# A two-block layer on one core: features-first stick attention, joined down rows, and steps put in another order

### What is the reference?

```python
# block 1
h = rms_norm(x, norm_mix)
u = h @ w_in                                   # lru_x, lru_g, q, k, v, 512 columns each
xc = causal_depthwise_conv(lru_x, conv_w, conv_b)
r, i = sigmoid(blockdiag(xc, w_rg) + b_rg), sigmoid(blockdiag(xc, w_ig) + b_ig)
log_a = -8 * r * softplus(-lam)
hl = scan(exp(log_a), sqrt(-expm1(2 * log_a)) * i * xc)
y_lru = gelu(lru_g) * hl
y_att = stick_breaking_attention(q, k, v)      # 8 heads of 64, causal, blocks of 128 queries
y = concat(rms_norm(y_lru, norm_lru_out), rms_norm(y_att, norm_att_out))
x = x + y @ w_out
gu = rms_norm(x, norm_ffn) @ w_ffn_in          # 2 x 2816 columns
x = x + (silu(gu[..., :2816]) * gu[..., 2816:]) @ w_ffn_out
x = rms_norm(x, norm_final)
# block 2
merged = sum(gates * branch_projections)       # neighbourhood, grouped-query, memory attention
x = layer_norm(alpha * x + merged @ w_out2)
gate, idx = top_k(softmax(x @ w_router), 64)   # 16 experts take 64 tokens each
ye = (silu(xs @ w_g) * (xs @ w_u)) @ w_down    # width 1024
x = layer_norm(alpha * x + scatter(gate * ye))
```

### What does the change do?

The stick's value product takes the values as weights and gives features first; its output is split at once into YAH and YAL, scaled by the norm's gain, and the norm's factor per token is applied when the product with w_out is added to X. A one-column product sums the squares of each turn. The recurrence's norm factor goes the same way. The convolution is made in two halves, the second unit of lru_g comes behind the decay, and the decay's constants are made early. The projections of the second half of the heads are filler in half units, and both first-half products with w_out are filler. The feed-forward's second product waits for four tiles of its input only, where before it waited for all. The norms of block 1 go tile by tile, and the gain of the last one is fetched behind the stick turns. The split of the merged branches is made in three steps, two of them ahead of the last units. Each partition's two down rows become neighbours in memory (8 KB in one piece), and the transposes of the hidden rows read every second column. A sixth expert tile is fetched once.

```diff
-    SC = at("SC", 92, [P, 2, S + 1])
-    RBC = at("RBC", 88.5, [P, S])
-    MSK = at("MSK", 205.5, [P, S])
+    SC = at("SC", 201.5, [P, 2, S + 1])
+    MSK = at("MSK", 205.5625, [P, S])
+    SQ = at("SQ", 80, [P, P])
+    YAL = at("YAL", 88.5, [P, 4, S], F32R)
...
-    ONCE = {n: at(f"ONCE{n}", kb, [P, 2048]) for n, kb in ((6, 36), (7, 44), (10, 197.5), (11, 181.5), (12, 189.5))}
+    ONCE = {n: at(f"ONCE{n}", kb, [P, 2048]) for n, kb in ((6, 36), (7, 44), (8, 56), (10, 197.5), (11, 181.5), (12, 189.5))}
     QT = at("QT", R0 + 16, [P, 4, S])
     KTT = at("KTT", R0 + 24, [P, 4, S])
     VT = at("VT", R0 + 32, [P, TT, 512])
-    YT = at("YT", R0 + 40, [P, TT, 512])
+    YAH = at("YAH", R0 + 40, [P, 4, S], F32R)
...
-        steps = TT if "ready" in kw else 1
-        return add("rms", dict(sd=steps, rc=steps, nrm=TT), src=src, dst=dst, d=d, grow=grow, kw=kw)
+        return add("rms", dict(sd=TT, rc=TT, nrm=TT), src=src, dst=dst, d=d, grow=grow, kw=kw)
...
-            mine[i].o = add("O", dict(pv=1, o=1, ohi=int(kind != "stick")), a=mine[i])
+            mine[i].o = add("O", dict(pv=1, o=1, ohi=1, sq=int(kind == "stick")), a=mine[i])
...
+            lxu = plan[-1]
             tx(MEMT, MH, ML, KT, 2, landed=(mem_in, 16))
-    lxu = plan[-1]
-    conv = add("conv", dict(conv=1), after=lxu)
-    for j in range(2):
-        unit(win, 512 + UC * j, KT, "F", "copy", dst=lambda r, j=j: LG[:, 2 * j + r, :])
-    lgu = plan[-1]
-    add("lgate", dict(gmm=8, sig=8), after=lgu)
-
-    def queries(j):
-        return unit(win, 1024 + UC * j, KT, "F", "scaled", dst=lambda r: QT[:, 2 * j + r, :], scale=0.125)
-
-    def keys(j):
-        return unit(win, 1536 + UC * j, KT, "F", "copy", dst=lambda r: KTT[:, 2 * j + r, :])
-
-    def vals(j):
-        return unit(win, 2048 + UC * j, KT, "T", "copy", dst=lambda r: VT[:, 2 * r:2 * r + 2, UC * j:UC * j + UC])
-
-    qkv = []
+            add("conv", dict(conv=1), after=lxu, half=0)
+            add("lprep", dict(lexp=1, lgl=1))
+    add("conv", dict(conv=1), after=plan[-1], half=1)
+
+    def lg(j):
+        return unit(win, 512 + UC * j, KT, "F", "copy", dst=lambda r: LG[:, 2 * j + r, :])
+
+    lg(0)
+    add("lgate", dict(gmm=8, sig=8))
+    add("ahead", {}, u=len(units))
+    add("ldecay", dict(lt=1, lm2=1))
+    lgu = lg(1)
+
+    def made(args, kw, now):
+        return unit(*args, **kw) if now else (args, kw)
+
+    def queries(j, now=True):
+        return made((win, 1024 + UC * j, KT, "F", "scaled"), dict(dst=lambda r: QT[:, 2 * j + r, :], scale=0.125), now)
+
+    def keys(j, now=True):
+        return made((win, 1536 + UC * j, KT, "F", "copy"), dict(dst=lambda r: KTT[:, 2 * j + r, :]), now)
+
+    def vals(j, now=True):
+        return made((win, 2048 + UC * j, KT, "T", "copy"),
+                    dict(dst=lambda r: VT[:, 2 * r:2 * r + 2, UC * j:UC * j + UC]), now)
+
+    qkv, keyed = [], []
     queries(0)
-    add("ldecay", dict(lexp=1, lgl=1, lt=1, lm2=1), after=lgu)
-    keys(0)
     add("lroot", dict(lsq=2, lin=1), after=lgu)
-    add("lscan", dict(lrec=1), after=lgu)
+    add("lscan", dict(lrec=1))
+    keyed.append(keys(0))
     qkv.append(vals(0))
     add("sigset", {})
 
     def norm_sum():
-        st = add("lnorm", dict(res=1, evA=1, yn=1), after=qkv[1], who=["act"], r0=len(results))
+        st = add("lnorm", dict(res=1, evA=1, lrs=1), after=qkv[1], who=["act"], r0=len(results))
         take_banks(st)
 
     def out_half(j, h):
-        return unit(w_out[0], 512 * j, 4, "wide", "accX", src=("xl", "xa")[h], row0=512 * h)
-
-    fill = {0: [lambda: queries(1)], 2: [lambda: keys(1)], 4: [lambda: qkv.append(vals(1))],
-            6: [lambda: add("lsquare", dict(ysq=1), after=qkv[1])], 7: [norm_sum],
-            9: [lambda: add("lsplit", dict(yhi=4, ylo=4), after=qkv[1])], 10: [memk(0)], 12: [memk(1)],
-            14: [lambda: out_half(0, 0)]}
-    last = attention("stick", 4, 4, fill, lambda i: qkv[i // 8])
-    rms(YT, YT, 512, after=last)
-    out_half(1, 0)
-    tx(YT, XH[:, 4:8], XL[:, 4:8], 4, TT, scale=V_GATT, feeds="xa")
+        return unit(w_out[0], 512 * j, 4, "wide", "accX", src=("xl", "ya")[h], row0=512 * h, part=h)
+
+    def halves(part):
+        return in_two(*part[0], **part[1])
+
+    q1, k1, v1 = (halves(f(1, False)) for f in (queries, keys, vals))
+    fill = {0: [q1[0]], 1: [q1[1]], 2: [k1[0]], 3: [lambda: keyed.append(k1[1]())], 4: [v1[0]],
+            5: [lambda: qkv.append(v1[1]())], 6: [lambda: add("lsquare", dict(ysq=1), after=qkv[1]), memk(0)],
+            7: [lambda: add("lsum", dict(ysm=1))],
+            8: [norm_sum, lambda: add("lsplit", dict(yhi=4, ylo=4), after=qkv[1])], 9: [memk(1)],
+            11: [lambda: out_half(0, 0)], 13: [lambda: out_half(1, 0)]}
+    stick_last = attention("stick", 4, 4, fill, lambda i: qkv[i // 8])
+    add("asum", dict(ass=1, asq=1, arc=1, rat=1), after=stick_last)
+    add("gains", {})
...
+                     later=max(0, nf - k0 - 4))
...
+    def msplit(f0, n):
+        add("msplit", dict(ms_hi=n, ms_lo=n), n0=f0, n=n)
+
+    for f, j in ((branch, 0), (branch, 1), (gate, 2), (gate, 3), (branch, 2), (branch, 3)):
         whole(f(2, j))
         if f is branch and j == 0:
             add("reload", {})
+        if f is gate and j == 3:
+            msplit(0, 4)
+        if f is branch and j >= 2:
+            msplit(2 * j, 2)
     y_done = (na_last, gl, ml)
-    add("msplit", dict(ms_hi=KT, ms_lo=KT), after=plan[-1])
+    mix_first = len(units)
     for k0 in (0, 4):
         for j in range(2):
-            unit(w_out2[0], 512 * j, 4, "wide", "accX" if k0 else "mixX", k0=k0, row0=P * k0)
+            unit(w_out2[0], 512 * j, 4, "wide", "accX" if k0 else "mixX", k0=k0, row0=P * k0,
+                 later=KT - k0 - 4)
...
+        if a.att == "stick":
+            q = slice(a.qt[0] * P, a.qt[0] * P + P)
+            return PV[:, 0:P], YAH[:, a.h, q], YAL[:, a.h, q]
...
-    dn_v = w_down[0].rearrange("e (i k p) d -> p (e i) k d", k=2, p=P)
+    dn_v = w_down[0].rearrange("e (i p k) d -> p (e i) (k d)", k=2, p=P)
...
-                    T.matmul(HB[:, 0:CAP], SG[:, 0:P], ident[0:CAP, 0:CAP], start=True, stop=True)
+                    T.matmul(HB[:, 0:CAP], SG[:, 0:2 * P:2], ident[0:CAP, 0:CAP], start=True, stop=True)
                     for f in range(1, KT):
-                        ins = T.transpose(HB[:, CAP * f:CAP * f + CAP], SG[:, f * P:f * P + P], ident[0:CAP, 0:CAP])
+                        c = slice(f // 2 * 2 * P + f % 2, f // 2 * 2 * P + 2 * P, 2)
+                        ins = T.transpose(HB[:, CAP * f:CAP * f + CAP], SG[:, c], ident[0:CAP, 0:CAP])
...
-            if st is fin:
-                wait(pool, "evD", st.at)
+            if st.kind == "gains":
+                wait(pool, "qk", st.at)
                 pool.dma_start(GFIN[:, :], rows[0].partition_broadcast(P)).then_inc(rows_in, 16)
...
+                if st is fin:
+                    act.preload_act_table_set("sqrt_and_others")
                 for t in range(TT):
-                    if st.src is YT:
-                        wait(act, "o", st.at)
-                    else:
-                        wait(act, "evD", st.at, TT - 1 - t)
-                    if st.dst is YT:
-                        dump = PB[:, t // 2, t % 2, :]
-                    else:
-                        dump = (XN[:, t, :] if t == TT - 1 else
-                                (PB[:, t, :, :] if t < 2 else PT[:, :, :]).rearrange("p a b -> p (a b)"))
-                    ins = A(dump, st.src[:, t, :], ACT.Square, accum_out=ST[:, t:t + 1])
-                link(ins)
-                A(ST[:, 4:8], ST[:, 0:4], ACT.Sqrt, scale=1.0 / st.d, bias=eps6).then_inc(s["sd"], 1)
+                    wait(act, "evD", st.at, TT - 1 - t)
+                    dump = (XN[:, t, :] if t == TT - 1 else
+                            (PB[:, t, :, :] if t < 2 else PT[:, :, :]).rearrange("p a b -> p (a b)"))
+                    link(A(dump, st.src[:, t, :], ACT.Square, accum_out=ST[:, t:t + 1]))
+                    A(ST[:, 4 + t:5 + t], ST[:, t:t + 1], ACT.Sqrt, scale=1.0 / st.d, bias=eps6).then_inc(s["sd"], 1)
...
-                A(RBC[:, :], LIN[lin_of[st.r0]][:, :], ACT.Sqrt, scale=1.0 / 512, bias=eps6).then_inc(s["evA"], 1)
+                A(ST[:, 32:36], LIN[lin_of[st.r0]][:, 0:TT], ACT.Sqrt, scale=1.0 / 512, bias=eps6).then_inc(s["evA"], 1)
                 act.preload_act_table_set("sigmoid_and_others")
             elif k == "lsplit":
-                act.wait_ge(s["yn"], 1)
+                wait(act, "res", st.after.end)
...
+            elif k == "asum":
+                act.wait_ge(s["asq"], 1)
+                A(ST[:, 36:40], ST[:, 124:128], ACT.Sqrt, scale=1.0 / 512, bias=eps6).then_inc(s["arc"], 1)
+            elif k == "O" and st.a.att == "stick":
+                src, hi, _ = features(st.a)
+                act.wait_ge(s["pv"], st.a.n + 1)
+                A(SQ[:, :], src, ACT.Square).then_inc(s["sq"], 1)
```

(130 more changed lines are left out.)

23 lines of the change are left out of this document (11 added, 12 removed).

### Where does the old version spend its time?

How to read it: one execution, slowest core, us unless ns; L and a number is a source line. 1 busy time by engine, 2 the same in 40 slices (tenths; PEclk the granted TensorE clock), 3 DMA queues, 4 the chain that set the end, 5 groups by cost and what they waited for, 6 DMA issues and landing times.

```text
span 1738.2 us, 20706 instructions
## 1 busy us (share of the span) xinstructions
PE 1591.8 (92%) x7944; PEld 1115.5 (64%) x7944; DVE 729.7 (42%) x1097; ACT 529.8 (30%) x833; POOL 122.8 (7%) x156
## 2 busy tenths in 40 slices
PE   6989799999999998998989989998699999999996
PEld 5667678887887877987667768776333534434332
DVE  4454654434334335384434444355432222321224
ACT  4363434421222223224444433233121213112112
POOL 3000000000000000031101110001600000000002
PEclk9999689999999999999999999999799999999998
DMA  6121022333332323533201212337399999999994
GB/s 214 58 73 57 17 73 73 97 97 97 97 97 89 87 88 118 152 97 98 74 25 54 69 41 73 130 97 312 121 380 416 413 417 415 416 421 415 417 418 183
DMA packets 145095, 307.90 MB, mean 177 GB/s; under 512 B 7328, under 2 KB 98848, under 8 KB 128624
## 3 DMA queue, kind: packets, MB, share of 16 engines
q1 hardware_dynamic: 138992, 294.67, 45.9%
q0 software_dynamic: 3024, 9.10, 1.8%
q10 hardware_dynamic: 2992, 2.91, 0.6%
HBM read 300.36 MB, written 4.56 MB: 175 GB/s over the span
## 4 chain that ended last, share of the span: by engine, by line
PE 77%; DMA 8%; DVE 7%; issue 3%; ACT 3%; ACTq 1%; POOL 0%; SPq 0%; POOLq 0%; DVEq 0%
PE bank L1084 13%; PE bank L1763 11%; PE bank L1765 11%; PE bank L1764 11%; PE bank L1771 4%; PE bank L1772 4%; PE bank L1773 4%; DMA RING<-w_down 3%; DMA RING<-w_gu 3%; PE bank L1810 2%; PE bank L1901 2%; PE bank L1095 2%; PE bank L1039 2%; PE bank L1040 1%; PE bank L1780 1%
## 5 line engine op out<-in xcount | busy, mean ns | idle before, releaser
L1763 PE MATMUL bank<-XH,WH 128*128 128x512 f32 x768 | 305.9, 398 | 9.9 <-DVE WL L1442 4.5
L1764 PE MATMUL bank<-XL,WH 128*128 128x512 f32 x768 | 302.2, 393 | 0.0
L1765 PE MATMUL bank<-XH,WL 128*128 128x512 f32 x768 | 302.1, 393 | 0.0
L1442 DVE TENSOR_TENSOR WL<-RAW,WH 128x2048 fp32r<-128x2048 f32 (+1 forms) x91 | 194.1, 2133 | 155.2 <-ACT WH L1248 155.2
L1084 PE MATMUL bank<-RING,XS 128*64 128x512 f32 x488 | 225.5, 611 | 11.9 <-DMA RING<-w_gu 7.2
L1085 PE MATMUL bank<-RING,XS 128*64 128x512 f32 x496 | 229.1, 611 | 0.0
L1248 ACT ACTIVATE WH<-RAW 128x2048 fp32r<-128x2048 f32 (+1 forms) x91 | 161.8, 1778 | 149.6 <-PE bank L1773 123.5
L1763 PEld LDWEIGHTS bank<-XH,WH 128*128 128x128 f32 x768 | 146.7, 191 | 43.6 <-DVE WL L1442 8.9
L1765 PEld LDWEIGHTS bank<-XH,WL 128*128 128x128 f32 x768 | 146.2, 190 | 31.3
L1764 PEld LDWEIGHTS bank<-XL,WH 128*128 128x128 f32 x768 | 146.5, 191 | 30.0 <-issue 0.2
L1084 PEld LDWEIGHTS bank<-RING,XS 128*64 128x64 f32 x488 | 64.5, 139 | 144.8 <-issue 140.3
(11 more groups left out here) (328 smaller groups left out, 2496.7 us busy)
## 6 DMA issues: line engine op xcount, KB each, us to landing
RING<-w_gu SPq DMA_DIRECT2D x123, 1024.0 KB, 13.5
RING<-w_down SPq DMA_DIRECT2D x64, 1024.0 KB, 11.0
RAW<-w_in SPq DMA_DIRECT2D x66, 512.0 KB, 4.8
RAW<-w_ffn_in SPq DMA_DIRECT2D x44, 512.0 KB, 4.7
RAW<-w_ffn_out SPq DMA_DIRECT2D x20, 512.0 KB, 4.4
RAW<-w_out SPq DMA_DIRECT2D x16, 512.0 KB, 4.5
RAW<-w_branch SPq DMA_DIRECT2D x24, 256.0 KB, 3.0
ONCE<-w_gu SPq DMA_DIRECT2D x5, 1024.0 KB, 16.3
```

What stands on the lines that cost most here:

```text
L1442: V.tensor_tensor(WL[:, u % 2, :n], RAW[:, u % 2, :n], WH[:, u % 2, :n].bitcast(F32), ALU.subtract).then_inc(s["w_lo"], 1)
L1763: T.matmul(bank[:, :st.nt], wh[:, k, c], hi, start=k == 0, stop=False)
L1764: T.matmul(bank[:, :st.nt], wh[:, k, c], lo, start=False, stop=False)
L1765: ins = T.matmul(bank[:, :st.nt], wl[:, k, c], hi, start=False, stop=k == st.K - 1)
```

### How long did it take before?

| what | us |
|---|---|
| time, median of 3 (1744.07 to 1746.35) | 1744.4 |
| profiled execution, its own time | 1740.37 |
| its span | 1738.2 |
| TensorE busy in the span | 1591.8 |
| TensorE idle, 94 to 125 us (recurrence) | 7.97 of 31 |
| TensorE idle, 125 to 265 us (stick turns), clock 0.77 to 1.00 | 18.11 of 140 |
| sum of squares of the recurrence, L1883, from 191.11 us | 5.66 |
| reciprocal after it, RBC L1686, from 197.51 us | 3.37 |
| 16 transposes of a norm step, L1867, from 892.49 us | 3.16 |
| TensorE idle, 672 to 696 us (last norm of block 1) | 5.93 of 24 |
| TensorE idle, 1311 to 1715 us (experts) | 20.64 of 404 |

### Did it help?

New time over old: 0.9766, so faster.

The changed kernel takes 1704.11 us, median of four (1702.49 to 1704.63), against 1744.24 us before (median of four too; three of them gave the 1744.4 us shown ahead of the prediction): a ratio of 0.9766, with a 95% interval of 0.9749 to 0.9783. That is 40.1 us less. Of the executions behind the tables, one of the kernel with two later waits was slow, 2543.80 us at a granted clock of 0.58, and no ratio uses it. The span of the profiled executions fell from 1738.2 to 1702.4 us, by 35.8. The profiled execution of before is itself 3.9 us under its median, so about 4 of the 40 us lie where no trace shows them.

A forecast was written before the change was run, and what follows sets the result against it. TensorE was taken to bound the kernel up to the experts, the weight stream in them. Terms of 27 (stick stage and recurrence), 15 (later) and 6 us (experts) sum to 48 from 1744.4: 1696 us, range 1678 to 1718.

The forecast's parts named there:

- the value product: Stick stage: a full value product falls from 3.31 to 1.09 us, shorter ones gain less; estimated 11 us over sixteen.
- the fillers as a cost: Stick stage: the extra sums and squares, and turns left without filler, give 3 us back.
- the token-first norm: Stick stage: the token-first norm and its transposes were 4 us, counted as gained.
- recurrence and convolution: Ahead of the stick turns: reordering removes most of a 6.4 us wait and some behind the convolution, 7 us.
- the recurrence's norm: Recurrence: loses its wide sum of squares (5.66 us), broadcast reciprocal (3.37 us) and most of the wait behind: 8 us.
- the later waits: Behind the stick stage: second feed-forward product's waits, last block-1 norm and early mix split together save 15 us.
- The last norm: Last norm of block 1: loses the 3.94 us gain transfer and starts by tile, 5 us.
- The mix split: Split of the merged branches: making it early saves 3 of 3.6 us of wait.
- the experts: Experts' weight stream: joined 8 KB down rows give 4 us, one more tile fetched ahead 2 us, together 6 us.
- The tile fetched ahead: Experts: one more tile fetched ahead leaves 1 MB less to stream, 2 us.
- the end shifts with the start of the experts: Experts: TensorE still idles under the weight stream, so time gained ahead should shift the end one for one.
- The way to the other side: Attention turns without filler wait on ScalarE, TensorE's clock drops, the experts' earlier start is lost in the stream: about 1752 us.

The follow-up runs named there:

- the kernel with two later waits: The changed kernel with the feed-forward's second product waiting for all input tiles and block 1's last norm gain fetched when that norm begins: 1718.30 us, ratio 0.9848.

### Why the prediction came near in its sum, and which steps were wrong

The prediction was 1696 us with a range of 1678 to 1718; 1704.1 us was measured, against 1744.2 before. The sum was 48 us where 40 came. Most of its terms miss, nearly all too high and one with the wrong sign, so it is in part luck that the sum came near.

**The main cause.** The gain comes from the stick stage (the first stick scores to the transposes ahead of the feed-forward: 181.3 to 159.8 us, 21.5 less) and from two waits of TensorE behind it (from those transposes to the broadcast of the router's choice: 925.5 to 912.0 us, 13.5 less). In the stick stage TensorE's idle time fell from 18.2 to 13.5 us and its granted clock rose from 0.86 to 0.93, and no single part holds that. Undone alone, the fillers cost 8.6 us of that stage, the recurrence's narrow norm 6.6, the form of the value product 4.6; that is 19.8 of 21.5 if they simply add. Some of it, up to 3 us with the fillers and up to 2 with the norm, came from where the experiments set the steps, so 15 to 20 us are the three parts'. The remainder stays open; where its code is the same the stage repeats within 2.3 us. With the wait for all input tiles of the feed-forward's second product and the late fetch of the last gain put back, the kernel took 1718.3 us, 14.2 more than the change.

**Wrong: the value product, 11 us.** The step took a full product from 3.31 to 1.09 us. The first of these rows had been read at a granted clock of 0.50, the second at full clock. With the old product put into the changed kernel, a full one takes 1.90 us at clock 1.00, and the stage grew by 4.6 us, not 11. With the old fillers put back instead, the new product takes 1.98 us at clock 0.50 in two of its four full turns: the clock went with the fillers, not with the product.

**Wrong: the fillers as a cost.** The prediction charged 3 us for turns left without filler, extra sums and squares. The extra sums do cost (6.7 us of TensorE), but half units as fillers in more turns shorten the waits for the probabilities: with the old fillers put back these were 10.6 us in place of 6.7, the stage's clock 0.91 in place of 0.93, and the kernel took 1712.5 us. The product's overestimate and this miss cancelled, so by luck the stage came out near its forecast of 20.

**Wrong: the token-first norm, 4 us.** From the end of the last value product to the transposes ahead of the feed-forward it is 42.1 us before, and 42.0 us in the changed kernel with the old fillers, which has the same units there. The 16 transposes of the normed output (1.91 us) went, and the last sums of squares with their wait (0.59, 1.01 and 0.59 us) came in their place.

**Wrong: recurrence and convolution, 7 us.** The first stick scores began at 125.3 us in both traces. Two waits of 4.2 and 6.4 us on split weight tiles became 3.3 and 7.8: VectorE makes the split behind the 7.8 us only after the recurrence step that stands ahead of it in its order. With the old order put back the kernel took 1700.9 us, no slower.

**Right in kind, with a size misread: the recurrence's norm, 8 us.** Its wide sum of squares was counted at 5.66 us, a row read at a granted clock of 0.62; put back into the changed kernel that sum takes 3.7 us at clock 1.00. There the wide norm cost 6.6 us of the stage, up to 2 of them by where the split then stood, and the kernel took 1708.6 us.

**Right in kind, partly mis-sized: the later waits, 15 us.** The wait for all tiles of the second feed-forward product, counted at 6.9 us, was worth 8.8: from the first transposes to the last addition to X it is 373.9 us before and 365.1 after. The last norm, counted at 5 us, gave 4.3 (17.8 to 13.5 us up to the next product); with the late gain put back it takes 19.1 us although it still starts by tile, so the gain transfer holds all of that. The mix split, counted at 3 us, gave next to nothing: its wait of 3.6 us became one of 2.1 behind a weight tile, and the stretch from that next product to the router's broadcast went from 533.8 to 533.4 us.

**Wrong in size: the experts, 6 us.** The rate while down rows land rose from 408 to 419 GB/s, nearly as forecast. But the stretch shortened by only 0.8 us in the trace. By an estimate a sag of the stream to 371 GB/s cost 2.3 us of it, in one execution. The tile fetched ahead, counted at 2 us, shows no gain there: with one tile more in hand the stream stood longer at its start. In the windows over its first 30 us the DMA share is 0.98, 0.99 and 0.76 before, and 1.00, 0.84 and 0.70 after, 1.9 us more idle, where 1 MB takes 2.5 us to stream at 421 GB/s. A kernel without the sixth tile was not run, so this cause is read from the trace only.

**Right: the end shifts with the start of the experts.** The router's broadcast came 35.0 us earlier and the span became 35.8 us shorter. The way to the other side, turns at the lower clock and the gain lost in the weight stream, did not come about; its 1752 us was worked out from no row.

Open: about 4 of the 40 us, the difference between the profiled execution of before (1740.4 us) and its median (1744.2); 2 to 6 us of the stick stage; and how much of what the joined rows give, 1.5 to 4.5 us of the experts' stretch, reaches the end in the median.

### What carries over to other kernels?

Before two durations are subtracted, read the granted clock of both stretches: a row at the lower clock may be nearly twice as long as the same work at full clock (3.51 and 1.90 us here), and a shorter instruction then brings less than the rows say: 4.6 us here, where better placed filler brought 5 to 9. Busy time saved in a stage with waits is worth less than it says; put the part back alone and look at a place further down that both kernels pass. When steps are reordered on one engine, follow the order of the engine that feeds it: here VectorE's order, not TensorE's, set where the wait of 7.8 us stands.

### What did the runs show of the hardware?

- Down rows in pieces of 8 KB per partition streamed at 419 GB/s (after the change, 1405 to 1425 us) and in pieces of 4 KB at 406 to 408 (before, 1446 to 1451 us; rows put apart again, 1405 to 1415 us), with a DMA share of 1.00 or more in both.
- The same expert code took from 502.5 to 505.5 us in the profiled executions of six kernels, with sags of the stream for which the rows show no cause: to 371 GB/s some 260 us behind the router's broadcast in the change, and to between 399 and 416 near the same place in the other five.
- The same matmul rows take nearly twice the time at half the granted clock: 16 records of the old product 1.90 us at 1.00 and 3.51 at 0.50, 16 records of the new one 1.09 at 1.00 and 1.98 at 0.50.
